# Decoder trunk in float32: order of a norm's passes and transposes changed, the norm folded into VectorE's two passes

**Profiler page.** The page is one execution under the profiler, slowest core; times in us unless marked ns, Lnnn a source line. Parts: engine busy times, 40 slices in busy tenths (PEclk is TensorE's granted clock), DMA queues, the critical chain, the costliest instruction groups (busy, mean ns, idle before and its releaser), DMA issues.

```text
span 1868.2 us, 25336 instructions
## 1 busy us (share of the span) xinstructions
PE 1781.7 (95%) x9906; PEld 1515.1 (81%) x9906; DVE 1501.2 (80%) x1733; ACT 1122.5 (60%) x1215; POOL 158.0 (8%) x205
## 2 busy tenths in 40 slices
PE   7898989999999998779999999999999999999996
PEld 7887887999999988657878878878778788788785
DVE  7987755696568686569898898898898988988987
ACT  5331444434343444347777777777777777778775
POOL 3300000792004000000000000000000000000000
PEclk9998999999999999969999999999999999999999
DMA  8442543756644455339999999999999999999995
GB/s 303 134 154 74 181 158 92 242 170 203 187 151 120 152 183 178 91 94 335 352 345 342 341 352 343 348 337 349 351 337 351 348 340 345 345 347 349 333 348 200
DMA packets 246704, 481.29 MB, mean 258 GB/s; under 512 B 14784, under 2 KB 16848, under 8 KB 246448
## 3 DMA queue, kind: packets, MB, share of 16 engines
q1 hardware_dynamic: 243408, 468.25, 73.3%
q0 software_dynamic: 2752, 9.24, 1.5%
q10 hardware_dynamic: 416, 2.10, 0.3%
HBM read 478.48 MB, written 1.05 MB: 257 GB/s over the span
## 4 chain that ended last, share of the span: by engine, by line
PE 88%; DVE 8%; ACT 2%; issue 1%; DMA 1%; SPq 0%; POOLq 0%; POOL 0%; DVEq 0%; ACTq 0%
PE ps L1815 17%; PE ps L1814 17%; PE ps L1818 17%; PE ps L1461 6%; PE ps L1466 6%; PE ps L1462 6%; PE ps L1479 3%; PE ps L1480 3%; PE ps L1484 3%; DVE w_lo L803 2%; PE ps L1766 2%; PE ps L1772 1%; PE ps L1807 1%; PE ps L1554 1%; PE ps L1689 1%
## 5 line engine op out<-in xcount | busy, mean ns | idle before, releaser
L803 DVE TENSOR_TENSOR w_lo<-raw,w_hi 128x1024 fp32r<-128x1024 f32 x889 | 1096.5, 1256 | 263.6 <-ACT w_hi L540 145.8
L752 ACT ACTIVATE w_hi<-raw 128x1024 fp32r<-128x1024 f32 x672 | 705.0, 1061 | 178.5 <-PE ps L1818 177.1
L540 ACT ACTIVATE w_hi<-raw 128x1024 fp32r<-128x1024 f32 x217 | 228.1, 1058 | 294.9 <-PE ps L1466 202.5
L1814 PE MATMUL ps<-w_hi,xe 128*128 128x512 f32 x896 | 369.5, 412 | 0.7 <-issue 0.7
L1815 PE MATMUL ps<-w_hi,xe 128*128 128x512 f32 x896 | 355.6, 397 | 0.0
L1818 PE MATMUL ps<-w_lo,xe 128*128 128x512 f32 x896 | 282.3, 396 | 0.0
L1461 PE MATMUL ps<-xs,w_hi 128*128 128x256 f32 x1024 | 259.2, 290 | 22.0 <-DVE xs L1058 9.7
L1462 PE MATMUL ps<-xs,w_hi 128*128 128x256 f32 x1024 | 256.5, 287 | 0.0
L1461 PEld LDWEIGHTS ps<-xs,w_hi 128*128 128x128 f32 x1024 | 200.8, 196 | 26.0 <-DVE xs L1058 10.6
L1815 PEld LDWEIGHTS ps<-w_hi,xe 128*128 128x128 f32 x896 | 169.1, 189 | 42.7 <-issue 5.7
L1814 PEld LDWEIGHTS ps<-w_hi,xe 128*128 128x128 f32 x896 | 169.1, 189 | 42.3 <-issue 6.7
(11 more groups left out here) (362 smaller groups left out, 1894.2 us busy)
## 6 DMA issues: line engine op xcount, KB each, us to landing
raw<-in_moe_w SPq DMA_DIRECT2D x675, 512.0 KB, 5.3
raw<-in_ffn_w SPq DMA_DIRECT2D x66, 512.0 KB, 4.4
raw<-in_w_in SPq DMA_DIRECT2D x48, 512.0 KB, 4.1
raw<-in_xa_wv SPq DMA_DIRECT2D x16, 512.0 KB, 3.7
raw<-in_xa_wk SPq DMA_DIRECT2D x16, 512.0 KB, 3.7
raw<-in_w_out SPq DMA_DIRECT2D x16, 512.0 KB, 3.7
raw<-in_xa_wq SPq DMA_DIRECT2D x16, 512.0 KB, 4.3
raw<-in_xa_wo SPq DMA_DIRECT2D x16, 512.0 KB, 4.3
```

What stands on the lines that cost most here:

```text
L540: nc.scalar.activation(w_hi[:, n % SPLIT, :], raw[:, n % RAW, :], ACT.Copy).then_inc(hi_ready, 1)
L752: nc.scalar.activation(w_hi[:, m % SPLIT, :], raw[:, m % RAW, :], ACT.Copy).then_inc(hi_ready, 1)
L803: tt(w_lo[:, n % SPLIT, :], raw[:, n % RAW, :], w_hi[:, n % SPLIT, :].bitcast(F32), ALU.subtract).then_inc(lo_ready, 1)
L1814: mm(ps[:, bank, :], x_hi(k0 + i), wh[:, i, :], start=(first_ and i == 0), stop=False, skip_group_check=True)
```

**Timings so far.**

| | before |
|---|---|
| median of 3 runs | 1869.0 us (1865.86 to 1869.07) |
| the profiled execution: its own time, its span | 1870.07 us, 1868.2 us |
| TensorE matmuls busy | 1781.7 us, 95% |
| VectorE busy | 1501.2 us, 80% |
| ScalarE busy | 1122.5 us, 60% |
| GpSimd busy | 158.0 us, 8% |
| mean granted TensorE clock | 0.976 |
| chain that ended last: TensorE, VectorE, ScalarE | 88%, 8%, 2% |
| HBM traffic over the span | 257 GB/s |

**Computes.**

```python
def layer_norm(x, g, b):
    xf = x.astype(jnp.float32)
    mu = jnp.mean(xf, axis=-1, keepdims=True)
    xc = xf - mu
    var = jnp.mean(xc * xc, axis=-1, keepdims=True)
    return (xc * lax.rsqrt(var + LN_EPS)).astype(x.dtype) * g + b
...
    for l in range(DEPTH):
        y = hybrid_mixer(x, w_in[l], ...)
        x = layer_norm(ALPHA * x + y, ln_mix_g[l], ln_mix_b[l])
        y = cross_attention(x, mem, xa_wq[l], xa_wk[l], xa_wv[l], xa_wo[l])
        x = layer_norm(ALPHA * x + y, ln_xa_g[l], ln_xa_b[l])
        if l % 2 == 0:
            y = swiglu_ffn(x, ffn_w1[l // 2], ffn_w3[l // 2], ffn_w2[l // 2])
        else:
            y = moe_ffn(x, moe_router[l // 2], moe_w1[l // 2], moe_w3[l // 2], moe_w2[l // 2])
        x = layer_norm(ALPHA * x + y, ln_ffn_g[l], ln_ffn_b[l])
```

**Patch.** ScalarE's pass `normalise` and the shift are gone. VectorE's first pass is now (x - mean) * g and its second is that times rstd, plus b. Statistics and variance of tile 0 stand ahead of the residual of tile 1. In norms 0 to 3 both tiles are turned ahead of the filler's last unit; ScalarE's two copies follow one another, ahead of the evacuation of the filler's result, and VectorE's two differences follow one another, behind the split of the filler's last unit. The same edits as for norm 0 below are made at the other norms.

```diff
-            def normalise(i, tensor):
-
-                for t in range(TT):
-                    act.wait_ge(ln_shift, TT * i + t + 1)
-                    nc.scalar.activation(tensor[:, t, :], tensor[:, t, :], ACT.Identity,
-                                         scale=tiny[:, 4 * t + 2:4 * t + 3], bias=tiny[:, 4 * t + 3:4 * t + 4]
-                                         ).then_inc(ln_norm, 1)
...
                 splits_to(gemms[("out", l, 1)]["end"])
-                normalise(3 * l, x_tok)
                 splits_to(gemms[("k", l, 1)]["end"] - 1)
-                hi_of_x(3 * l, (0,))
+                hi_of_x(3 * l)
                 keys(l, 1)
-                hi_of_x(3 * l, (1,))
...
             passes(0)
-            normalise(5, acc)
...
             def layer_norm(i, sources, tensor, released=None, scaled=True):
 
-                def shift(t):
-
-                    dve.wait_ge(ln_rstd, TT * i + t + 1)
-                    stt(tiny[:, 4 * t + 3:4 * t + 4], tiny[:, 4 * t:4 * t + 1], -1.0, tiny[:, 4 * t + 2:4 * t + 3],
-                        ALU.mult, ALU.mult).then_inc(ln_shift, 1)
-
                 st = tiny[:, 32:56].rearrange("p (t h s) -> p t h s", t=TT, h=2)
+
+                def statistics(t, half):
+                    add(nc.vector.bn_stats(st[:, t, half, :], tensor[:, t, 512 * half:512 * half + 512]))
+
+                def variance(t):
+                    settle()
+                    link(nc.vector.bn_aggr(tiny[:, 4 * t:4 * t + 2], st[:, t, :, :].rearrange("p h s -> p (h s)")))
+                    ts(tiny[:, 8 + t:9 + t], tiny[:, 4 * t + 1:4 * t + 2], LN_EPS, None, ALU.add).then_inc(ln_var, 1)
+
                 if not scaled:
                     for t in range(TT):
                         released(t)
-                        if t:
-                            shift(t - 1)
                         for half in range(2):
-                            add(nc.vector.bn_stats(st[:, t, half, :], tensor[:, t, 512 * half:512 * half + 512]))
-                        settle()
-                        link(nc.vector.bn_aggr(tiny[:, 4 * t:4 * t + 2], st[:, t, :, :].rearrange("p h s -> p (h s)")))
-                        ts(tiny[:, 8 + t:9 + t], tiny[:, 4 * t + 1:4 * t + 2], LN_EPS, None, ALU.add).then_inc(ln_var, 1)
+                            statistics(t, half)
+                        variance(t)
                 for half in range(2) if scaled else ():
                     wait, bank, release = sources[half]
                     wait()
...
                         last = stt(xt, xt, ALPHA, bank(t), ALU.mult, ALU.add)
                         if t == TT - 1:
                             release(last)
+                            settle()
+                            released[half]()
                         else:
                             link(last)
-                    for t in range(TT):
-                        if t == TT - 1:
-                            settle()
-                            released[half]()
-                        add(nc.vector.bn_stats(st[:, t, half, :], tensor[:, t, 512 * half:512 * half + 512]))
+                        statistics(t, half)
                         if half:
-                            settle()
-                            link(nc.vector.bn_aggr(tiny[:, 4 * t:4 * t + 2], st[:, t, :, :].rearrange("p h s -> p (h s)")))
-                            ts(tiny[:, 8 + t:9 + t], tiny[:, 4 * t + 1:4 * t + 2], LN_EPS, None, ALU.add).then_inc(ln_var, 1)
-                for t in range(TT) if scaled else (TT - 1,):
-                    shift(t)
+                            variance(t)
 
                 def rest(t):
-                    dve.wait_ge(ln_norm, TT * i + t + 1)
                     if t == 0:
                         dve.wait_ge(ln_in, 32 * (i + 1))
-                    link(tt(tensor[:, t, :], tensor[:, t, :], ln_gb[:, 0, :], ALU.mult))
-                    tt(tensor[:, t, :], tensor[:, t, :], ln_gb[:, 1, :], ALU.add).then_inc(ln_done if i < 5 else out_ready, 1)
+                    link(stt(tensor[:, t, :], tensor[:, t, :], tiny[:, 4 * t:4 * t + 1], ln_gb[:, 0, :], ALU.subtract, ALU.mult))
+                    dve.wait_ge(ln_rstd, TT * i + t + 1)
+                    stt(tensor[:, t, :], tensor[:, t, :], tiny[:, 4 * t + 2:4 * t + 3], ln_gb[:, 1, :],
+                        ALU.mult, ALU.add).then_inc(ln_done if i < 5 else out_ready, 1)
                 return rest
 
             def rest_and_filler(i, rest, filler):
 
                 first_, end = gemms[filler]["first"], gemms[filler]["end"]
                 rest(0)
+                rest(1)
                 splits_to(first_ + 1)
-                rest(1)
-                lo_of_x(i, (0,))
-                splits_to(end - 2)
-                lo_of_x(i, (1,))
+                lo_of_x(i)
                 splits_to(end)
...
-            def turn_first(i, filler):
-
-                return lambda n: turn_x(i, (0,)) if n == gemms[filler]["end"] - 2 else None
+            def turn_inside(i, filler):
+
+                return lambda n: turn_x(i) if n == gemms[filler]["end"] - 2 else None
...
-                by_feature(("k", l, 1), *mem_hl, hook=turn_first(3 * l, ("k", l, 1)))
-                turn_x(3 * l, (1,))
+                by_feature(("k", l, 1), *mem_hl, hook=turn_inside(3 * l, ("k", l, 1)))
                 pe.wait_ge(xt_ready, TT * (3 * l + 1))
...
-                    by_token(("v", 1, 0), *mem_hl, hook=turn_first(1, ("v", 1, 0)))
-                turn_x(3 * l + 1, (1,) if l == 0 else range(TT))
+                    by_token(("v", 1, 0), *mem_hl, hook=turn_inside(1, ("v", 1, 0)))
+                else:
+                    turn_x(3 * l + 1)
```

More of the change, by code:

```diff
@@ L308, in build_trunk @@
         mx_ready = sem("mx_ready")
-        ln_var, ln_rstd, ln_shift, ln_norm = sem("ln_var"), sem("ln_rstd"), sem("ln_shift"), sem("ln_norm")
+        ln_var, ln_rstd = sem("ln_var"), sem("ln_rstd")
         ln_done, xt_done, xt_hi, xt_ready = sem("ln_done"), sem("xt_done"), sem("xt_hi"), sem("xt_ready")
@@ L698, in _ @@
                 splits_to(gemms[("o", l, 1)]["end"])
-                normalise(3 * l + 1, x_tok)
                 if l == 0:
                     splits_to(gemms[("v", 1, 0)]["end"] - 1)
-                hi_of_x(3 * l + 1, (0,))
+                hi_of_x(3 * l + 1)
                 if l == 0:
                     values(1, 0)
-                hi_of_x(3 * l + 1, (1,))
                 if l == 0:
@@ L714, in _ @@
                     splits_to(gemms[("ffn2", len(FF_CHUNKS) - 1, 1)]["end"])
-                    normalise(2, x_tok)
                     splits_to(gemms[("k", 1, 0)]["end"] - 1)
-                    hi_of_x(2, (0,))
+                    hi_of_x(2)
                     act.wait_ge(bb_ready, 2)
                     keys(1, 0)
-                    hi_of_x(2, (1,))
             act.wait_ge(ln_done, 2 * 5)
@@ L1732, in _ @@
                     down(len(FF_CHUNKS) - 1)
-                    by_feature(("k", 1, 0), *mem_hl, hook=turn_first(2, ("k", 1, 0)))
-                    turn_x(2, (1,))
+                    by_feature(("k", 1, 0), *mem_hl, hook=turn_inside(2, ("k", 1, 0)))
             pe.wait_ge(router_ready, 1)
```

**Effect.** Faster: a run takes 0.91% less time than it did.

The kernel with the change took 1850.8 us (median of 4 runs, 1849.94 to 1853.59), the kernel before in the same comparison 1869.0 us. The ratio is 0.9909, with a 95% interval of 0.9891 to 0.9926: 18.2 us faster, and by the interval at least 13.8. The profiled execution of the change took 1853.59 us, the longest of the four.

The account below looks back on a forecast made before the run. TensorE was taken to bound the kernel; 9.7 - 0.8 + 1.5 + 1.4 + 0.9 = 12.7 us gained, less some tenths, gave a predicted 1857 us, range 1853 to 1862 us.

Parts of the forecast that it names:

- The four seams: Norms 0 to 3, with filler gemm: TensorE's 2.4 us waits vanish nearly whole, 9.7 us less four seams of 0.2 us.
- The granted clock: Unit behind the first wait: clock 0.57, sixteen matmuls 0.21 us apart instead of 0.12; about 1.5 us regained.
- Norm 4, which has no filler: Norm without filler: its passes end at 796.3 instead of 797.7, a direct gain of 1.4 us.
- The end of the kernel: Last norm: variance 0.15 us earlier, passes end at 1864.2 instead of 1865.1, a gain of 0.9 us.
- Weight splits and a later wait taking some tenths back: Deduction from the 12.7 us sum: weight splits or a later wait take back some tenths.
- The move of VectorE's last filler split behind the second tile: Filler norm: the split moves to about 326.5, but its product is needed only near 328.3.
- the whole shift reached the end: Expert stage: paced by TensorE, so the time gained earlier should reach the kernel's end.
- The forecast's way to a slower kernel: Scalar-operand pass takes twice 1.22 us: each norm grows 4.9 us, six 29 us, ending near 1886 us; chance of slower 0.02.

**Why the direction was right and the time was not.**

The main cause of the gain is that TensorE no longer waits behind the turned tiles of norms 0 to 3. Against the kernel before on the same chip the change gained 16.4 us (1868.1 to 1851.8 us; 18.2 us in the first comparison), and 9.5 us of it are those four waits, by the matmuls of the two profiles lined up. The next part is the granted clock that the same waits cost TensorE: 3.6 us, where the forecast had 1.5. A seam is here the stretch from a norm's transposes to the first product of the next gemm; the fold is the part of the change that takes scale and shift into VectorE's two passes; a unit is one block of 128 x 1024 weights.

- **The four seams: forecast 8.9 us, measured 9.5.** The forecast took four waits of 2.4 us and left 0.2 us for each new seam. Norms 0 and 3 had no new wait; norms 1 and 2 had 0.64 and 0.34 us, more than the 0.1 to 0.3 that the forecast worked out for norm 1. The next gemm started without idle time at all four. That the sum still came out above the forecast is because a seam whose wait vanished whole gave 2.6 us, not 2.4. With the new order alone, ScalarE's pass kept, the seams returned 6.2 us and the kernel took 1856.3 us against 1868.1: the order is the larger part. The fold, which has the second tile ready sooner, adds the other 3.3 us at the seams.
- **The granted clock: forecast 1.5 us, measured 3.6.** This is the step that failed: the forecast took the half clock that the waits bring as a single slow unit, 1.5 us in all. It priced it by the one place where the profile of before showed it right behind a seam, the unit behind norm 0. But a profile is one execution, and the half clock moves between executions. Over the profiles of before and of all variants a TensorE wait of 2.4 us at norms 0 to 3 was followed by a unit at half clock in 7 of 12 cases, about 1.5 us each; where the wait was gone, filled or at most 1.3 us long, in 0 of 20. Four waits at that rate make 3.5 us. With the four waits kept and TensorE given useless matmuls in them the kernel before fell from 1868.2 to 1864.6 us, 3.6 us (2.2 to 5.8 by the interval), with nothing else changed. In another run the fold was kept and the second tile put back behind the filler at all four norms. Then 2.8 of the 16.4 us of gain were left, so the waits cost 13.6 us, 4.1 more than their own 9.5. With the second tile put back at norms 0 and 3 alone the kernel took 9.6 us more than the whole change, where the waits are 5.2 us of it; at norms 1 and 2 alone 5.7 us more, where they are 4.3.
- **Norm 4, which has no filler: forecast 1.4 us, measured 1.0.** The last variance came 0.2 us later, since the second residual now stands behind the first tile's statistics, and a pass with a per-token scalar took 1.28 us, the plain one 1.22.
- **The end of the kernel: forecast 0.9 us, measured 1.3 and 1.7 in two profiles.** The norm itself gave 0.65 us: the variance came 0.05 us earlier, not the 0.15 of the forecast, and the passes were a little longer than assumed. The rest is that VectorE's first addition of the last norm started 1.5 and 1.9 us after TensorE's first product there instead of 2.6 us. With the order alone, whose last norm is as before, it started after 1.8 us, and in the kernel before with filled waits after 2.2 us, so the difference does not need the fold; what it comes from was not tried.
- **Weight splits and a later wait taking some tenths back: none seen.** The move of VectorE's last filler split behind the second tile cost nothing, and the whole shift reached the end, as forecast.
- **The forecast's way to a slower kernel, a full-width pass with a scalar at twice the time of the plain one: not so.** It took 1.28 us against 1.22; the half-width pass had pointed to that.

The measured terms add up to 9.5 + 3.6 + 1.0 + 1.3 = 15.4 us of the 16.4; about 1 us is not assigned, which is within the uncertainty of the 3.6. It may be clock too: an execution spent 95 us at half clock before and 76 us with the change (twice the missing share of the clock times the span), and the filled waits took away only 9. But part of that time lies in waits, where it costs nothing, so this stays open. From the 1869.0 us of the first comparison these terms give 1853.6 us, 0.6 above the lower end of the forecast's range; the measured 1850.8 lies lower by the unassigned 1 us and by the 1.8 us by which the two comparisons differ.

Whether a wait ahead of attention also brings half clock into attention stays open. Layer 1 speaks against it: attention there had half clock in a kernel with no wait at norm 3, and none in a kernel with that wait. Layer 0 speaks for it: attention took 30.1 to 30.2 us in the three kernels with an unfilled 2.4 us wait at norm 0, and 28.8 to 29.0 us in four of the other five (30.3 in the fifth, which has a wait of 0.5 us). With one profile each, neither shows a cause.

The Trainium skill ("TensorE: Matmul & The Clock Gate", section "HAM oscillation — how this bites in real kernels") describes this kind of loss: a wait between bursts of matmuls, about 3 to 5 us long in its case, lets the clock fall to half, and the next burst pays. The traces agree in 7 of the 12 waits of 2.4 us, with a granted clock of 0.57 to 0.63 over the first unit behind and its matmuls 0.21 us apart instead of 0.12; behind the other 5 the clock stayed full.

**What to carry to other kernels.**

Price a recurring wait of TensorE by its length and by the clock behind it, and take the chance of half clock from several executions, not from the one that was profiled: here it added more than a third to the worth of the waits. To learn whether the clock is a cost of its own, fill the waits with matmuls that compute nothing needed and see what the time does. Where a filler gemm hides a chain of other engines, put all of the chain's TensorE work ahead of the filler's last unit if its inputs are there within about a microsecond: at norms 1 and 2 with the order alone a wait of 1.3 us ahead of that unit stood in place of 2.4 us behind it, and 1.1 to 1.2 us were gained.

**What the runs showed of the hardware.**

- Waits of only 2.4 us at norms 0 to 3, with TensorE busy on both sides, were followed by half clock in 7 of 12 cases; waits of 0.3 to 1.3 us at the same norms in none of 10.
- 72 additional matmuls, 18 in each of four waits of 2.4 us, made the kernel 3.6 us faster (2.2 to 5.8).
- GpSimd's power on 128 x 1 took 0.56 us in its first use in a norm and 1.52 us in the second, which now runs beside VectorE's pass with two inputs from SBUF; before, beside no such pass, it took 0.55 us. It ended 0.4 us after that pass. Nothing waited for it here. The Trainium skill ("SBUF — State Buffer", section "SBUF: two separate sides") says that a VectorE instruction with two inputs in SBUF and a GpSimd instruction that reads SBUF take turns on a shared pair of ports, each holding it for a whole instruction; the 1.52 us of the second use, with its end behind that of the pass, agree with that. The fold brings it (1.52 us with the fold alone, 0.55 us with the order alone); that the ports are the reason was not isolated.
